# Unscaled first projection, later turns of the rows for the gate, and the sample's small matmuls in groups of eight

**Trace summary.** How to read it: one execution, slowest core, us unless ns; L and a number is a source line. 1 busy time by engine, 2 the same in 40 slices (tenths; PEclk the granted TensorE clock), 3 DMA queues, 4 the chain that set the end, 5 groups by cost and what they waited for, 6 DMA issues and landing times.

```text
span 1863.3 us, 22551 instructions
## 1 busy us (share of the span) xinstructions
PE 1765.1 (95%) x7924; PEld 901.0 (48%) x7924; DVE 544.0 (29%) x1693; ACT 387.5 (21%) x914; POOL 19.5 (1%) x37
## 2 busy tenths in 40 slices
PE   7999999999999999999999999999999999999998
PEld 5777777777765334333333333333333333334333
DVE  2434443443542002123213231223213231224113
ACT  1423533542441113201111001001111001003003
POOL 0000000000000000000000000000000000000000
PEclk9999999999999999999999999999999999999999
DMA  9443543442431924799999999999999999999401
GB/s 265 112 116 87 147 127 99 130 136 82 113 125 61 363 92 164 303 426 428 427 427 427 427 427 428 428 426 428 427 427 427 426 425 427 425 424 348 161 23 51
DMA packets 209631, 522.38 MB, mean 280 GB/s; under 512 B 18801, under 2 KB 139625, under 8 KB 158193
## 3 DMA queue, kind: packets, MB, share of 16 engines
q1 hardware_dynamic: 199328, 516.29, 71.0%
q0 software_dynamic: 2304, 4.86, 0.7%
q10 hardware_dynamic: 7968, 0.83, 0.3%
HBM read 521.58 MB, written 12.28 MB: 287 GB/s over the span
## 4 chain that ended last, share of the span: by engine, by line
PE 75%; DMA 18%; DVE 4%; ACT 2%; issue 1%; SPq 0%; DVEq 0%; ACTq 0%
PE ps L601 71%; DMA ring<-in_w_down_dram 17%; PE ps L604 3%; DVE ring L1726 1%; ACT ring L1238 1%; DVE hb L1853 1%; PE ps L1110 0%; DMA x<-in_x_prompt_dram 0%; DVE ring L1722 0%; ACT hb L1238 0%; SPq L496 0%; DMA pp_rows<-hb 0%; PE ps L757 0%; PE ps L761 0%; DVE mixT L1861 0%
## 5 line engine op out<-in xcount | busy, mean ns | idle before, releaser
L601 PE MATMUL ps<-ring,hT 128*64 128x512 f32 x2048 | 457.0, 596 | 25.0 <-DMA ring<-in_w_up_dram 25.0
L601 PE MATMUL ps<-hT,ring 128*128 128x288 f32 x1536 | 409.6, 414 | 0.0
L601 PE MATMUL ps<-ring,mixT 128*64 128x512 f32 (+2 forms) x1408 | 365.4, 598 | 35.5 <-DMA ring<-in_w_down_dram 25.4
L601 PEld LDWEIGHTS ps<-hT,ring 128*128 128x128 f32 x1536 | 283.5, 192 | 72.1 <-issue 1.9
L601 PEld LDWEIGHTS ps<-ring,hT 128*64 128x64 f32 x2048 | 145.7, 137 | 307.9 <-issue 305.2
L601 PEld LDWEIGHTS ps<-ring,mixT 128*64 128x64 f32 (+2 forms) x1408 | 124.7, 144 | 239.8 <-issue 238.1
L601 PE MATMUL ps<-ring,hb 128*128 128x512 f32 (+2 forms) x448 | 140.2, 554 | 0.0
L601 PE MATMUL ps<-mixT,wpT 128*128 128x512 f32 (+1 forms) x384 | 130.1, 601 | 0.0
L1238 ACT ACTIVATE hT<-ps 128x512 f32<-128x512 f32 (+1 forms) x76 | 37.5, 494 | 321.9 <-PE ps L601 236.4
L601 PEld LDWEIGHTS ps<-ring,hb 128*128 128x128 f32 (+2 forms) x448 | 59.8, 166 | 81.3 <-issue 78.5
L2044 DVE TENSOR_TENSOR x<-x,ps 128x512 f32<-128x512 f32 x128 | 87.9, 687 | 24.8 <-PE ps L601 23.2
(11 more groups left out here) (252 smaller groups left out, 1095.1 us busy)
## 6 DMA issues: line engine op xcount, KB each, us to landing
ring<-in_w_gate_dram SPq DMA_DIRECT2D x128, 1024.0 KB, 22.5
ring<-in_w_up_dram SPq DMA_DIRECT2D x128, 1024.0 KB, 24.4
ring<-in_w_down_dram SPq DMA_DIRECT2D x128, 1024.0 KB, 21.9
ring<-in_w_in_dram SPq DMA_DIRECT2D x48, 1024.0 KB, 5.5
ring<-in_w_out_dram SPq DMA_DIRECT2D x16, 1024.0 KB, 11.0
ring<-in_w_ple_gate_dram SPq DMA_DIRECT2D x16, 1024.0 KB, 13.3
hb<-in_state_delta_dram SPq DMA_DIRECT2D x8, 512.0 KB, 5.3
out_dram<-hb SPq DMA_DIRECT2D x8, 512.0 KB, 4.1
```

What stands on the lines that cost most here:

```text
L601: return pe.matmul(out, lhsT, rhs, start=start, stop=stop)
```

**Old kernel.**

| | before |
|---|---|
| median of 3 runs | 1865.09 us (1864.04 to 1865.33) |
| the profiled execution's own time | 1865.12 us |
| its span in the trace | 1863.3 us |
| TensorE matmul busy | 1765.1 us (95%) |
| TensorE weight loads busy | 901.0 us (48%) |
| VectorE busy | 544.0 us (29%) |
| ScalarE busy | 387.5 us (21%) |
| mean DMA rate | 280 GB/s |
| chain that ended last | TensorE 75%, DMA 18%, VectorE 4%, ScalarE 2% |

**Reference program.**

```python
h = rms_norm(x, g_mix)                      # x * rsqrt(mean(x*x)) * g, row by row
proj = h @ w_in                             # 2048 -> 6160 columns
...                                         # two mixers, eight heads each
x = x + concat([out_a, out_b]) @ w_out      # 2048 -> 2048
h2 = rms_norm(x, g_ffn)
x = x + hier_moe(h2, ...)                   # 32 experts, two for each row
gate = sigmoid(rms_norm(x, g_ple) @ w_ple_gate)   # 2048 -> 2048
x = x + (p @ w_ple) * gate
y = rms_norm(x, g_final)
```

**Modification.** At the start the raw turned x is scaled by the gain alone into `mixT`; the first three projection pieces take `mixT`, and their results are multiplied by the row norms (`qg`) on VectorE; `hT` is made beside that for the rest. The loads of x and of the constants change order. The last expert pair no longer turns rows, and its sample rows are added after the second of four quarters; x itself is turned after the additions, eight pieces ahead of the gate and eight inside its first quarter, in place of the sixteen `xs_mm`. The sample's matmuls of two groups of four are issued together in three quarters of the gate and in two of the output projection. Semaphores are renamed or merged to match.

```diff
+FIRST_SCALED = 3
+def on_vector(k):
+    return k >= 8 and k % 2 == 1
...
 # TensorE, start
+            for g in range(4):
+                x_transposes(0, g, 2 + g)
...
+            for k in range(KT):
+                last = tr(ps[:, 6, k * SAMPLE:(k + 1) * SAMPLE], x[0:SAMPLE, 2, k * P:(k + 1) * P], SAMPLE)
+            last.then_inc(norm["tile_T"], 1)
+            pe.wait_ge(ld["ld_x1"], 16)
+            for g in range(4):
+                if g:
+                    pe.wait_ge(norm["tile_out_v"], g)
+                x_transposes(1, g, (7, 2, 3, 4)[g])
...
-                        last = mm(ps[:, s % 2, 0:TOK], slot(s)[:, k * P:(k + 1) * P], hT[:, k, :], k == 0, k == KT - 1)
+                        if self.first and i < FIRST_SCALED:
+                            rows = mixT
+                        last = mm(ps[:, s % 2, 0:TOK], slot(s)[:, k * P:(k + 1) * P], rows[:, k, :], k == 0, k == KT - 1)
...
+            gemm.go(KT // 2)
+            pe.wait_ge(ld["ld_const"], 16)
+            pe.wait_ge(norm["hnorm"], 3)
+            for t in range(2):
+                mm(ps[:, 5, t * P:(t + 1) * P], C("ones"), T1[:, t, :])
+            mm(ps[:, 5, PROMPT:TOK], C("ones", SAMPLE), T1s[0:SAMPLE, :]).then_inc(dec["prep_mm"], 1)
+            gemm.go(KT // 2 + 2 * KT)
...
 # TensorE, output projection (q = 1, 2)
-                    if k % 4 == 3:
-                        for i in range(k - 3, k + 1):
+                    if k % 8 == 7:
+                        for i in range(k - 7, k + 1):
                             last = out_sample(q, i)
-                        last.then_inc(G["out_used"], 1)
+                            if i % 4 == 3:
+                                last.then_inc(G["out_used"], 1)
...
 # TensorE, expert pair
-                    elif not more:
-                        rows_turned(r, j - 1)
...
-                else:
-                    rows_turned(r, 3)
...
+                    if not more and n == 1:
+                        pe.wait_ge(M["y_a"], snap(n0 * 2 + 2))
+                        pe.wait_ge(M["y_v"], snap(n0 * 2 + 2))
+                        pe.wait_ge(M["add"], snap(n0 * 9 + 2))
+                        sample_rows(4)
+                if more:
+                    pe.wait_ge(M["add"], snap(n0 * 9 + 3))
+                    sample_rows(5)
+                else:
+                    pe.wait_ge(M["add"], snap(n0 * 9 + 6))
...
 # TensorE, before and in the gate
+            def x_turned(ks):
+                for k in ks:
+                    if k >= 3:
+                        gx_ready(k - 3)
+                    for t, (off, n) in enumerate(TILES):
+                        last = tr(ps[:, 5 + k % 3, off:off + n], x[0:n, t, k * P:(k + 1) * P], n)
+                    last.then_inc(F["xt_mm"], 1)
+            x_turned(range(0, 8))
             pe.wait_ge(M["add"], pe.snap(rounds * (PAIRS * 9)))
-            for k in range(KT):
-                if k >= 3:
-                    pe.wait_ge(F["gx"], k - 2)
-                mm(ps[:, (4, 6, 7)[k % 3], 0:TOK], yx[:, k * P:(k + 1) * P], wpT[:, :]).then_inc(F["xs_mm"], 1)
...
+                        if k == 4:
+                            x_turned(range(8, 12))
+                            pe.wait_ge(M["add"], pe.snap(rounds * (PAIRS * 9) + 1))
+                            x_turned(range(12, 16))
+                        gx_ready(k)
...
-                    if k % 4 == 3:
-                        for i in range(k - 3, k + 1):
+                    if k % 8 == 7:
+                        for i in range(k - 7, k + 1):
                             last = gate_sample(q, i)
-                        last.then_inc(F["gate_used"], 1)
+                            if i % 4 == 3:
+                                last.then_inc(F["gate_used"], 1)
...
 # ScalarE, behind the last pair (VectorE does the same for on_vector(k))
+            for k in range(KT):
+                if not on_vector(k):
+                    act.wait_ge(F["xt_mm"], k + 1)
+                    f(gx[:, k, :], ps[:, 5 + k % 3, 0:TOK], scale=gT[:, 2, k:k + 1]).then_inc(F["gx_a"], 1)
...
 # VectorE, start
+            def x_turned_out(done, t, g, bank):
+                v.wait_ge(norm["tile_T"], done)
+                tt(mixT[:, 4 * g:4 * g + 4, t * P:(t + 1) * P], ps[:, bank, :].rearrange("p (k n) -> p k n", k=4),
+                   gains(4 * g, 4, P), ALU.mult).then_inc(norm["tile_out_v"], 1)
+            def scaled(g):
+                tt(hT[:, 4 * g:4 * g + 4, :], mixT[:, 4 * g:4 * g + 4, :], qg.unsqueeze(1).to_broadcast([P, 4, TOK]),
+                   ALU.mult).then_inc(norm["h_out"], 1)
...
-            for k in range(KT):
-                hidden_out(k)
+            scaled(0)
+            scaled(1)
+            piece_scaled(0)
+            scaled(2)
+            scaled(3)
+            for s in range(1, FIRST_SCALED):
+                piece_scaled(s)
```

More of the change, by code:

```diff
@@ L1 @@
+import itertools
 from contextlib import ExitStack
@@ L103, in tail_slot, with gx_count @@
     return (MOE_SLOT + c % TAIL_SLOTS) % SLOTS
+def on_vector(k):
+    return k >= 8 and k % 2 == 1
+def gx_count(k):
+    return len([i for i in range(k + 1) if on_vector(i) == on_vector(k)])
 class Chain:
@@ L317, in trunk @@
         outs = sem("outs")
-        norm = sems("ss_zero", "rstd", "hnorm", "tile_T", "tile_out_v", "tile_out_a")
+        norm = sems("ss_zero", "rstd", "hnorm", "h_out", "tile_T", "tile_out_v")
         dec = sems("prep_mm", "prep_v", "prep_a", "abT_r")
-        E = sems("st_ld", "w_ld", "s0_ld", "st_T", "st_in", "vaT_T", "conv_r", "cs_r", "cs_T",
+        E = sems("st_ld", "w_ld", "s0_ld", "in_T", "st_in", "conv_r", "cs_r",
                  "cs_cp", "cs_st", "va_st", "s2_st", "sn_st", "qkv_r", "sq_r", "ss_mm", "qk_r", "tok_mm", "dd_r", "D_r",
@@ L336, in trunk @@
                  "h0", "h1", "xT_T", "xT_v", "xT_a", "y_mm", "y_v", "y_a", "c", "add", "used", "rank_r", "go", "moe_v")
-        F = sems("p_in", "wp_in", "pp_mm", "pp_r", "pp_st0", "pp_st1", "pp_in", "xs_mm", "gx", "gate_used", "gate_mm", "sig_r", "x_new",
-                 "y0_r", "y1_r", "gf_in")
+        F = sems("p_in", "wp_in", "pp_mm", "pp_r", "pp_st0", "pp_st1", "pp_in", "xt_mm", "gx_a", "gx_v", "gate_used", "gate_mm", "sig_r", "x_new",
+                 "y0_r", "y1_r")
         w_in = d["w_in"].rearrange("l (k p) n -> p (l k) n", p=P)
@@ L364, in _ @@
             sp.dma_start(cst[:, 0:P], d["consts"][:, 0:P]).then_inc(ld["ld_x0"], 16)
-            for t in range(2):
-                sp.dma_start(x[:, t, :], d["x_prompt"].rearrange("b (t p) n -> p (b t) n", p=P)[:, t, :]
-                             ).then_inc(ld[f"ld_x{t}"], 16)
+            x_prompt = d["x_prompt"].rearrange("b (t p) n -> p (b t) n", p=P)
+            sp.dma_start(x[:, 0, :], x_prompt[:, 0, :]).then_inc(ld["ld_x0"], 16)
             sp.dma_start(x[0:SAMPLE, 2, :], d["x_sample"].rearrange("b l n -> (b l) n")).then_inc(ld["ld_x2"], 16)
-            sp.dma_start(cst[:, P:], d["consts"][:, P:]).then_inc(ld["ld_const"], 16)
+            sp.dma_start(x[:, 1, :], x_prompt[:, 1, :]).then_inc(ld["ld_x1"], 16)
             def load_piece(s, col):
@@ L396, in _ @@
                 load_piece(s, piece_col[s])
-            sp.wait_ge(norm["tile_T"], KT)
+                if s == 0:
+                    sp.dma_start(cst[:, P:], d["consts"][:, P:]).then_inc(ld["ld_const"], 16)
+            sp.wait_ge(norm["rstd"], 1)
             load_state([s * WIDTH for s in range(3)])
@@ L547, in _ @@
                     sp.dma_start(gfin, d["g_final"].rearrange("(a n) -> a n", a=1).to_broadcast([P, D_MODEL])
-                                 ).then_inc(F["gf_in"], 16)
-            sp.wait_ge(F["xs_mm"], KT)
+                                 ).then_inc(F["pp_in"], 16)
+            sp.wait_ge(F["xt_mm"], KT)
             sp.wait_ge(F["pp_st0"], 16 * 8)
@@ L604, in tr, with x_transposes @@
                 return pe.transpose(out, in_, C("ident", n, n))
[L606 to L610, removed]
+            def x_transposes(t, g, bank):
+                for i in range(4):
+                    k = 4 * g + i
+                    last = tr(ps[:, bank, i * P:(i + 1) * P], x[:, t, k * P:(k + 1) * P], P)
                 last.then_inc(norm["tile_T"], 1)
             pe.wait_ge(ld["ld_x0"], 32)
[L614 to L631, removed]
+            for g in range(4):
+                x_transposes(0, g, 2 + g)
+            pe.wait_ge(ld["ld_conv"], 16 * 4)
+            tr(ps[:, 1, 0:96], cwr[:, :], 96)
+            tr(ps[:, 1, 96:96 + 3 * KT], grow[:, :], 3 * KT).then_inc(dec["prep_mm"], 1)
+            pe.wait_ge(ld["ld_x2"], 16)
+            for k in range(KT):
[6 more added lines that the diff above has]
+                x_transposes(1, g, (7, 2, 3, 4)[g])
             class Projection:
@@ L648, in go @@
                                 pe.wait_ge(piece_ev, emptied)
-                        if self.first and i == 0:
-                            pe.wait_ge(norm["tile_out_v"], k + 1)
```

(136 more changed lines are left out.)

**After the run.** The kernel now needs 1.1% less time.

| | before | after |
|---|---|---|
| median time | 1865.21 us (1864.04 to 1866.19, 4 runs) | 1844.26 us (1842.50 to 1844.91, 4 runs) |
| ratio to before | | 0.9886, 95% interval 0.9869 to 0.9904 |
| profiled execution, span | 1863.3 us | 1843.1 us |
| TensorE matmul busy | 1765.1 us | 1746.2 us |

The lead can be read off milestones, instructions that both traces have. The table is worked out from the timelines and chains of both.

A forecast was written before the change was run, and what follows sets the result against it. TensorE was taken to bound all three changed places, though not throughout. Gains of 6 (start), 4.5 (last pair and way to the gate) and 3 (groups) sum to 13.5 us, shaded to 12.5: 1852.5 us, range 1848 to 1858.5.

The forecast's parts named there:

- The turns end near 19 us.: At the start: the first transposes, sixteen at about 0.26 us, two small, sixteen at about 0.2, sixteen more, end near 19 us.
- The norm product, about 1.5 us, stands inside the projection.: At the start: the small norm product moves inside the first projection and costs about 1.5 us there.
- passes to the end: The start's 6 us gain reaches the kernel's end, because the projection and the heads behind it keep TensorE busy.
- TensorE waits for VectorE's scaled copies: At the start, between 6.30 and 26.33 us, TensorE waits for data, the row norms and VectorE's scaled copies.
- That is 2 us, not 8.7.: Last expert pair: removing 8.7 us of turns gains 2 us, since most of it hides the eighth w_down tile's transfer.
- From there to the gate about 17.5 us: From the last pair's end to the gate's first product: 20.0 us before; afterwards about 17.5, including eight turns inside the gate.
- Ten groups are merged: 3 us.: Sample's small products: one group costs about 0.3 us more than its products; merging ten such groups gains 3 us.

**Why the prediction was right in direction and too small.**

The main cause of the measured 21.0 us is the start: turns in batches, and the scaling by the norms moved behind the first projection. With the whole start put back the kernel took 1854.8 us in place of 1844.3, so the start is worth 10.6 us by the times (9.6 by the spans), where the prediction gave it 6. It failed there, in three terms of that sum.

- **"The turns end near 19 us."** They ended at 16.4, though the first began at 7.09 us instead of 6.30. The prediction priced the turns at 0.26 us, the rate of the first six before, and the sample's at 0.2. After, the first 16 took 3.68 us, 0.23 each, and the last 32 took 5.5 us, 0.17 each. This term was 2.6 us short.
- **"The norm product, about 1.5 us, stands inside the projection."** It took 0.94 us there, against 1.75 us ahead of the turns before: 0.6 us short.
- **A term that was missing.** Before, the first 64 products took 18.0 us; after, the first 64 take 5.06 us for 16 and about 11.8 for 48, at 0.245 us each. TensorE's products began slowly in both traces, and less so after: 1.2 us. The granted clock reads 1.00 in these stretches of both, so the column doesn't show the reason, and it stays open; the same kernel run again took 4.11 us for its first 16 products in place of 5.23. The page "TensorE: Matmul & The Clock Gate" of the Trainium skill, Part 1, says that the point at which the pace rises differs from run to run of one kernel. As far as the pace goes, these two executions, 5.23 and 4.11 us, agree.

That the lead "passes to the end" was right: 10.2 us behind the preparation, 9.8 us at the output projection 500 us later.

Which half of the start does it? About half each. With the batched turns but the scaling again ahead of the projection the kernel took 1849.4 us; with the deferred scaling but turns piece by piece in the old load order 1851.3 us; with neither 1854.8; with both 1844.3. Against neither, the preparation ended 4.8 us earlier with the batching alone, 4.0 us with the deferral alone and 10.4 us with both (64.16 us with neither, 59.33, 60.12 and 53.77). At the output projection, 500 us later, these leads were 5.0, 4.4 and 9.9 us. Both together exceed the sum by 1.5 and 0.5 us; kernels with the same start differ by up to 2.1 us at the end of the preparation, so no gain beyond the sum is shown. No run changes the load order alone; it is counted with the batching.

What each half removes can be read from the trace of before. Timelines of TensorE matmuls, of VectorE and of weight loads; the last line is of the changed kernel:

```profile
14.88 1.75 PE L601 MATMUL ps<-ring,cst 128*128 128x128 f32 x6 [3.03 <-DVE ring L1648]
17.73 8.67 PE L604 MATMUL ps<-cst,x 128*128 128x128 f32 x30 [1.10 <-DVE hT L1622]
22.14 0.52 DVE L1622 SCALAR_TENSOR_TENSOR hT<-ps,gT,ring 128x288 f32<-128x288 f32 x1 [0.34 <-PE ps L604]
22.65 0.53 PEld L604 LDWEIGHTS ps<-cst,x 32*128 32x128 f32 x3 [0.33 <-issue]
23.00 0.52 DVE L1622 SCALAR_TENSOR_TENSOR hT<-ps,gT,ring 128x288 f32<-128x288 f32 x1 [0.34 <-PE ps L604]
...
11.13 5.11 PEld L615 LDWEIGHTS ps<-cst,x 32*128 32x128 f32 x32
```

The deferral takes the norms off the path. Before, TensorE waited 3.03 us for VectorE's diagonal of norms, did the norm product in 1.75 us and waited 1.10 us for the first scaled copy; with the deferral alone the first product began 5.0 us earlier (21.56 against 26.58 us with neither). The batching shortens the turns themselves. The prediction said that TensorE waits for VectorE's scaled copies; but behind that one wait the 30 turns ran without a gap for 8.67 us, and VectorE waited up to 0.34 us for TensorE before each of its last seven copies. What slowed the turns shows in the weight loads: 0.33 us of idle time ahead of the 32-row load of each of these ten pieces, 3.3 us in all, and none among the last 32 loads in batches. The 30 turns took 8.67 us again, with the same ten gaps, when only the scaling was deferred. That the step from 128 rows to 32 makes the gap is read from where it stands; no run tests it alone.

**"That is 2 us, not 8.7."** Right. In the last pair the 8.7 us of turns went and the pair ended 2.7 us sooner, since 5.2 us came back as waits of TensorE: 1.28 and 1.24 us for the last w_down tiles, 0.98 us for w_up, and 1.7 us for copies by ScalarE and VectorE that the turns had covered. The prediction saw the transfer as the bound and left out the copies.

**"From there to the gate about 17.5 us" instead of 20.0.** It took 16.8 (12.5 to the gate's first product and 4.3 for the turns inside it). With the last pair and the way to the gate alone put back, the kernel took 1848.3 us, 4.0 more, beside a start that ran quicker in that trace; the stretch from the last pair to the end was 5.8 us longer, where the prediction said 4.5. What it didn't name is the clock: before, TensorE idled 2.16 us for VectorE's first combined rows and the granted clock was 0.79 over the next stretch, a mean of the two levels of 1.2 and 2.4 GHz; without that wait it stayed at 1.00, the full 2.4 GHz.

**"Ten groups are merged: 3 us."** Right within 0.2 us: with the sample's small products in fours again the output projection took 0.8 us longer and the gate 2.0, which is 0.2 and 0.33 us for each merged group. The page "TensorEngine Tiling (Array Packing)" of the Trainium skill, Key Properties, says that a change of the tiling mode drains TensorE. The trace agrees as far as weight loads show it: gaps of 0.76 and 0.84 us stand at the two ends of a run of small loads, whether it holds eight or sixteen.

**Not forecast: 1.6 us at the entry into the experts.** There the kernel before had the granted clock at 0.65 from 756 to 759 us, behind an idle time of 2.35 us; the changed kernel kept 1.00 behind 2.23 us. Windows of TensorE as above, before and after:

```profile
756.00:759.00 3.00, 3.00 (x11) 0.65 0.00 1
759.00:762.00 3.00, 3.00 (x16) 1.00 0.00 0
```

```profile
745.00:748.00 3.00, 3.00 (x15) 1.00 0.03 8
748.00:751.00 3.00, 3.00 (x16) 1.00 0.38 68
```

The change doesn't touch this place. The stretch from the output projection's end to the second expert pair took 72.1 to 72.3 us in the traces of the changed kernel, of its repetition, of the start put back and of the scaling put back, and 73.7 to 74.0 us in those of before, of the piecewise turns, of the last pair put back and of the sample's products in fours. So it is not one of the change's own gains, but a side effect or luck; which, no run settles.

The sum of what the traces show: 10.2 for the start, 2.8 for the groups, 5.8 for the last pair and the way to the gate, and 1.6 for the entry, 20.4 us, beside 20.2 us between the spans. The prediction had 6, 3, 4.5 and nothing, and then took another 1 us off.

**What to carry to other kernels.**

Before one engine's copies are taken for the pace of another, look at which of the two waits: here VectorE waited for TensorE, and TensorE's own loads stood idle 0.33 us in each of ten pieces of mixed shapes. Grouping small work by shape, with the load order that goes with it, was worth 4.8 us at the end of the stage, and moving a reduction off the path 4.0. Work that fills a wait for a transfer is worth the transfer's slack, not its own length: 8.7 us of turns were worth 2.7. And a wait of some 2 us before a dense stretch may cost again behind it in pace, so look at the products after each wait that a change takes away.

**What the runs showed of the hardware.**

- The same 32 turns took 5.51 and 5.52 us in two traces of the changed kernel and 3.11 us in two others with the same start (the last pair put back, the sample's products in fours), at a granted clock of 1.00 in all. Where they were quick, TensorE waited 1.23 us for VectorE instead, and the preparation still ended 1.4 to 2.1 us sooner.
- An idle time of 2.35 us was followed by a granted clock of 0.65 for 3 us, one of 2.23 us by 1.00; an idle time of 2.16 us before the gate was followed by 0.79 over 8 us in both traces that have it. The length of the wait alone doesn't tell which: at the entry into the experts the clock held behind 2.02 to 2.23 us in four traces and fell in four behind 2.12 to 2.35 us.
- Where turns of 128 rows and of 32 rows alternate, the weight loads showed 0.33 us of idle time ahead of each 32-row load at the start, and 0.17 us in the last expert pair; 32 turns grouped by shape showed none.
